# Mixture-of-experts stages in unsplit fp32: 64-row steps on two halves of the array's columns, experts ranked by count, overflow in a serial loop

### What does this kernel compute?

```python
g_idx = jnp.argmax(g_logits, axis=-1)                     # one of 4 groups
top_p, top_e = lax.top_k(softmax(e_logits_of_group), 2)   # two of its 8 experts
def expert_block(args):                                   # 128 rows of one expert
    xb, e = args
    hb = jax.nn.silu(xb @ w1[e]) * (xb @ w3[e])
    return hb @ w2[e]
y = ypad.reshape(-1, D)[dest] * weights[order][:, None]
return jnp.zeros_like(xt).at[tok].add(y)
```

### What was edited?

Weights are used as they come from memory, and each product is one plain fp32 matmul. Most steps hold 64 rows; gate and up (and the two halves of the last product) then go to the two halves of the array's columns. In f2 and f3 (plan SORTED) ten of the 32 steps hold 128 rows: experts 30 and 31, which come first, and the eight with the most tokens among the others; the chip ranks the experts by count. In f1 (plan IN_ORDER) all steps hold 64 rows. What does not fit goes to the loop behind, which now loads and computes one block after the other. Weights go through a ring of 16 pieces; 12 (f2, f3) or 16 (f1) are loaded in the routing phase. The loops over the experts are unrolled.

```diff
-MAXOV = 2 * NTA
+MAXOV = 16
+HALF = P // 2
+FIXED = (NE - 2, NE - 1)
+WIDE_AT = (4, 8, 11, 15, 18, 22, 25, 29)
+class Plan:
...
+    def wide(self, step):
+        return self.sorted and (step < len(self.fixed) or step in self.wide_at)
...
+IN_ORDER = Plan(tuple(range(NE)), ())
+SORTED = Plan(FIXED, WIDE_AT)
@@ route_phase
+            if plan.sorted:
+                pe.matmul(psI[0:NE, 192:193], run[:, n, :], tab[:, C_ONES:C_ONES + 1], start=True, stop=True).then_inc(c_mm, 1)
+                pe.wait_ge(order_done, 2)
+                pe.matmul(psI[:, 64:64 + 2 * NE], tab[0:NE, C_ONES:C_ONES + P], order[0:NE, :], start=True, stop=True
+                          ).then_inc(turn_mm, 1)
...
+                link(v.tensor_scalar(beats[0:NE, :], key[0:NE, :], mine[0:NE, 0:1], None, ALU.is_gt))
+                link(v.tensor_reduce(place[0:NE, :], beats[0:NE, :], AX.X, ALU.add))
...
@@ class Stream
+        for step in range(NE + 1):
+            if step < NE:
+                self.pieces += [(step, 0), (step, 1)]
+            if step:
+                self.pieces += [(step - 1, 4), (step - 1, 5)]
+            if step < NE:
+                self.pieces += [(step, 2), (step, 3)]
...
+        for q, (step, j) in enumerate(self.fetched[:self.n_first]):
+            sp.dma_start(self.raw[q][:, :], self.src[j][self.plan.fixed[step]]).then_inc(self.raw_in[q], 16)
@@ experts_phase, sync
+            for q in range(stream.n_first, len(stream.fetched)):
+                step, j = stream.fetched[q]
+                if q >= stream.ring:
+                    sp.wait_ge(used, stream.index[stream.fetched[q - stream.ring]] + 1)
+                if step < len(plan.fixed):
+                    src = stream.src[j][plan.fixed[step]]
+                else:
+                    e = sp.value_load(stream.perm[0:1, step:step + 1], min_val=0, max_val=NE - 1)
...
+                sp.dma_start(raw[q % stream.ring][:, :], src).then_inc(stream.raw_in[q % stream.ring], 16)
@@ experts_phase, tensor: up, a step of 64 rows
-                    mm = products(pe, out[:, :], [t[:, kk * P:(kk + 1) * P] for t in xT[q]],
-                                  [t[:, k * FF:(k + 1) * FF] for t in w[j]], kk == 0, kk == KD - 1)
+                    for k in ks:
+                        kk = 4 * half + k
+                        for z in range(2):
+                            lo = HALF * (1 - z)
+                            mm = pe.matmul(out[lo:lo + HALF, :], x[:, kk * HALF:(kk + 1) * HALF], w[z][:, k * FF:(k + 1) * FF],
+                                           start=(kk == 0), stop=(kk == KD - 1))
@@ down
+                            if wide[step]:
+                                out, lhs = py[:, half * 512:(half + 1) * 512], hT[:, kk * P:(kk + 1) * P]
+                            else:
+                                out, lhs = py[HALF * half:HALF * half + HALF, 0:512], hT[:, kk * HALF:(kk + 1) * HALF]
+                            mm = pe.matmul(out, lhs, w[:, c:c + 512], start=(kk == 0), stop=(kk == KF - 1))
@@ moe
+    first, more = (12, 4) if plan.sorted else (16, 0)
```

More of the change, by code:

```diff
@@ L58 @@
 C_FULL = C_TOK + NTA
-C_SLOT = C_FULL + NTA
-C_END = C_SLOT + NE
+C_END = C_FULL + NTA
+T_SLOT = 0
+T_FACT = T_SLOT + NE
+T_BASE = T_FACT + NE
+T_RANK = T_BASE + NE
+T_KEYS = T_RANK + NE
+T_KEYP = T_KEYS + NE
+T_END = T_KEYP + 1
 R_SCAN = 0
@@ L67, with __init__, ranks @@
 R_END = R_EYE + CH
+class Plan:
+    def __init__(self, fixed, wide_at):
+        self.fixed, self.wide_at = fixed, wide_at
+        self.sorted = len(fixed) < NE
+        self.n_wide = len(fixed) + len(wide_at) if self.sorted else 0
+    def wide(self, step):
+        return self.sorted and (step < len(self.fixed) or step in self.wide_at)
+    def ranks(self):
+        large, small = len(self.fixed), self.n_wide
+        out = list(range(len(self.fixed)))
+        for step in range(len(self.fixed), NE):
+            if self.wide(step):
+                out.append(large)
+                large += 1
+            else:
+                out.append(small)
+                small += 1
+        return out
+IN_ORDER = Plan(tuple(range(NE)), ())
+SORTED = Plan(FIXED, WIDE_AT)
 def band_at(t, length):
@@ L96, in constants @@
     c[:, C_TOK:C_TOK + NTA] = np.arange(NTA)[None, :] * P + p[:, None] + 1
-    c[:, C_FULL:C_FULL + NTA] = (np.arange(NTA)[None, :] + 1) * P
-    c[:, C_SLOT:C_SLOT + NE] = np.arange(NE)[None, :] * P + p[:, None]
+    c[:, C_FULL:C_FULL + NTA] = np.arange(NTA)[None, :] * P
+    halves = 2 * (p % HALF) + p // HALF
+    m = np.zeros((P, T_END), np.float32)
+    m[:, T_SLOT:T_SLOT + NE] = np.arange(NE)[None, :] * 2 * P + halves[:, None]
+    ranks, wide = SORTED.ranks(), np.array([SORTED.wide(i) for i in range(NE)])
+    m[:, T_FACT:T_FACT + NE] = np.where(wide, P, 2 * P)[None, :]
+    m[:, T_BASE:T_BASE + NE] = np.where(wide[None, :], p[:, None], halves[:, None])
+    m[:, T_RANK:T_RANK + NE] = np.array(ranks)[None, :]
+    keys = -np.arange(NE, dtype=np.float32)
+    for i, e in enumerate(FIXED):
+        keys[e] += (len(FIXED) - i) << 20
+    m[:, T_KEYS:T_KEYS + NE] = keys[None, :]
+    m[0:NE, T_KEYP] = keys
     for v, t in enumerate((1, 0, 3)):
@@ L1973, in _ @@
             link(v.tensor_reduce(pos[:, :, :], rank[:, :, :, :], AX.X, ALU.add))
[L1974 to L1980, removed]
+            flat = lambda z: z[:, :, :, :].rearrange("p k t e -> p (k t) e")
@@ new lines, in _ @@
+            spread = lambda row: row.unsqueeze(1).to_broadcast([P, 2 * n, NE])
+            if plan.sorted:
+                v.wait_ge(turn_mm, 1)
+                link(v.tensor_scalar(turn[:, 0:NE], psI[:, 64:64 + NE], -1.0, None, ALU.add))
+                link(v.tensor_copy(turn[:, NE:2 * NE], psI[:, 64 + NE:64 + 2 * NE]))
+                for k in range(2):
+                    link(v.tensor_tensor(tid[:, k, :, :], turn[:, 0:NE].unsqueeze(1).to_broadcast([P, n, NE]),
+                                         ef[:, k, :].unsqueeze(2).to_broadcast([P, n, NE]), ALU.is_equal))
+                    v.tensor_tensor(tid[:, k, :, :], tid[:, k, :, :], tokens, ALU.mult).then_inc(tid_done, 1)
+                link(v.tensor_tensor(flat(rank), flat(oh), spread(turn[:, NE:2 * NE]), ALU.mult))
+                link(v.tensor_reduce(spare[:, :, :], rank[:, :, :, :], AX.X, ALU.add))
+                v.tensor_copy(late[:, :, :, 0], pos[:, :, :]).then_inc(own, 1)
+                v.scalar_tensor_tensor(out=late[:, :, :, 1], in0=pos[:, :, :], scalar=float(HALF), in1=spare[:, :, :], op0=ALU.add,
+                                       op1=ALU.subtract).then_inc(own, 1)
+                link.n += 2
+                v.wait_ge(own, link.n)
+                rows = tab[:, C_IO:C_IO + P].rearrange("p (h q) -> p h q", q=HALF).unsqueeze(1).to_broadcast([P, n, 2, HALF])
+                for k in range(2):
+                    v.tensor_tensor(at[:, k, :, :].rearrange("p t (h q) -> p t h q", q=HALF), rows,
+                                    late[:, k, :, :].unsqueeze(3).to_broadcast([P, n, 2, HALF]), ALU.is_equal).then_inc(at_done, 1)
+            else:
+                rows = tab[:, C_IO:C_IO + HALF].unsqueeze(1).unsqueeze(1).to_broadcast([P, n, 2, HALF])
+                for k in range(2):
+                    v.tensor_tensor(at[:, k, :, :].rearrange("p t (h q) -> p t h q", q=HALF), rows,
+                                    pos[:, k, :].unsqueeze(2).unsqueeze(3).to_broadcast([P, n, 2, HALF]), ALU.is_equal
+                                    ).then_inc(at_done, 1)
@@ L2031 @@
 class Stream:
-    PIECES = 6
+    PER = 6
     COLS = KD * FF // 2
[L2038 to L2042, removed]
-    def first(self, sp):
-        for i in range(self.PIECES):
-            sp.dma_start(self.raw[i][:, :], self.src[i][0]).then_inc(self.raw_in[i], 16)
@@ L2050, in experts_phase, with __init__ @@
-def experts_phase(nc, name, tab, stream, n, hbuf, ybuf, R):
+    def __init__(self, s, w1, w3, w2, plan, table, first):
+        self.plan, self.table, self.n_first = plan, table, first
+        self.perm = s.sb("perm", [P, NE], I32)
+        self.raw = [s.sb(f"raw{i}", [P, self.COLS]) for i in range(first)]
+        self.raw_in = [s.sem(f"raw{i}") for i in range(first)]
+        parts = [w.rearrange("e (p k) n -> e p (k n)", p=P)[:, :, i * self.COLS:(i + 1) * self.COLS]
+                 for i in range(2) for w in (w1, w3)]
+        parts += [w2.rearrange("e (p k) n -> e p (k n)", p=P)[:, :, i * self.COLS:(i + 1) * self.COLS] for i in range(2)]
+        self.src = parts
+        self.pieces = []
+        for step in range(NE + 1):
[5 more added lines that the diff above has]
+                self.pieces += [(step, 2), (step, 3)]
+        self.index = {piece: q for q, piece in enumerate(self.pieces)}
+        known = [p for p in self.pieces if p[0] < len(plan.fixed)]
+        self.fetched = known + [p for p in self.pieces if p[0] >= len(plan.fixed)]
+        self.place = {piece: q for q, piece in enumerate(self.fetched)}
@@ new lines, in grow, with have @@
```

(293 more changed lines are left out.)

257 lines of the change are left out of this document (84 added, 173 removed).

### What did one profiled run look like?

One profiled execution on the slowest core, in us unless ns is written; L12 is line 12 of the kernel. 1 busy time (PEld: TensorE's weight loads), 2 busy tenths in 40 slices (PEclk: granted clock), 3 DMA queues, 4 the chain that ended last, 5 costly groups with the idle time before them and its releaser, 6 DMA issues. The chain is left out here.

```text
span 3680.4 us, 49719 instructions
## 1 busy us (share of the span) xinstructions
PE 3133.7 (85%) x18592; PEld 2547.0 (69%) x18592; DVE 2445.8 (66%) x2671; ACT 1928.7 (52%) x2207; POOL 635.0 (17%) x553
## 2 busy tenths in 40 slices
PE   7787967879999967769859999992998859999994
PEld 5685745668888855647648888882776748888883
DVE  3534265379999963455369999985215559999984
ACT  3312243257777752226147777763216537777762
POOL 0240000112222211001102222211004202222211
PEclk9898978889999988889969999995998979999997
DMA  4004364579999954410459999974111159999993
GB/s 127 1 9 146 109 250 164 185 271 369 371 373 370 363 212 158 154 37 2 149 215 371 374 379 383 376 288 149 46 46 29 60 188 377 370 363 366 362 346 121
DMA packets 227987, 830.59 MB, mean 226 GB/s; under 512 B 71150, under 2 KB 95598, under 8 KB 147196
## 3 DMA queue, kind: packets, MB, share of 16 engines
q1 hardware_dynamic: 187244, 733.57, 54.2%
q0 software_dynamic: 40448, 94.45, 6.9%
q10 hardware_dynamic: 144, 0.52, 0.0%
HBM read 814.46 MB, written 85.43 MB: 245 GB/s over the span
## 5 line engine op out<-in xcount | busy, mean ns | idle before, releaser
L184 DVE TENSOR_TENSOR f3e_w_lo<-f_raw,f3e_w_hi 128x2048 fp32r<-128x2048 f32 x198 | 446.7, 2285 | 5.3 <-ACT f3e_w_hi L179 5.2
L184 DVE TENSOR_TENSOR f2e_w_lo<-f_raw,f2e_w_hi 128x2048 fp32r<-128x2048 f32 x192 | 433.3, 2284 | 5.3 <-ACT f2e_w_hi L179 5.3
L184 DVE TENSOR_TENSOR f1e_w_lo<-f_raw,f1e_w_hi 128x2048 fp32r<-128x2048 f32 x192 | 433.3, 2285 | 4.7 <-ACT f1e_w_hi L179 4.7
L179 ACT ACTIVATE f3e_w_hi<-f_raw 128x2048 fp32r<-128x2048 f32 x198 | 370.8, 1909 | 0.3 <-issue 0.3
L179 ACT ACTIVATE f1e_w_hi<-f_raw 128x2048 fp32r<-128x2048 f32 x192 | 359.8, 1910 | 0.0
L179 ACT ACTIVATE f2e_w_hi<-f_raw 128x2048 fp32r<-128x2048 f32 x192 | 359.8, 1910 | 0.0
L190 PE MATMUL l_psum_acc<-l_w_hi,m_hT_hi 128*128 128x512 f32 x288 | 116.5, 405 | 29.8 <-DVE l_w_lo L184 29.8
L184 DVE TENSOR_TENSOR l_w_lo<-l_raw,l_w_hi 128x512 fp32r<-128x512 f32 x70 | 48.0, 691 | 135.8 <-ACT l_w_hi L179 135.7
L2130 POOL DMA_INDIRECT ybuf<-f3e_y,g_dst x32 | 67.8, 2120 | 341.2 <-DVE f3e_y L2336 341.2
L2130 POOL DMA_INDIRECT ybuf<-f2e_y,g_dst x32 | 67.4, 2105 | 341.6 <-DVE f2e_y L2336 331.1
L2130 POOL DMA_INDIRECT ybuf<-f1e_y,g_dst x32 | 67.8, 2117 | 338.7 <-DVE f1e_y L2336 338.7
(11 more groups left out here) (822 smaller groups left out, 8915.1 us busy)
## 6 DMA issues: line engine op xcount, KB each, us to landing
f_raw<-in_moe_w_dram SPq DMA_DIRECT2D x390, 1024.0 KB, 7.5
f_raw<-in_w_gate_dram SPq DMA_DIRECT2D x64, 1024.0 KB, 7.9
f_raw<-in_w_up_dram SPq DMA_DIRECT2D x64, 1024.0 KB, 7.4
f_raw<-in_w_down_dram SPq DMA_DIRECT2D x64, 1024.0 KB, 7.3
l_adaw<-in_ada_w_dram POOLq DMA_DIRECT2D x24, 1024.0 KB, 7.5
ybuf<-m_zeros SPq DMA_DIRECT2D x11, 2048.0 KB, 17.4
l_raw<-in_w_in_dram SPq DMA_DIRECT2D x56, 256.0 KB, 2.7
lg_adaw<-in_ada_w_dram POOLq DMA_DIRECT2D x8, 1024.0 KB, 7.2
```

What stands on the lines that cost most here:

```text
L179: return act.activation(dst, src, ACT.Copy)
L184: return v.tensor_tensor(dst, src, hi.bitcast(F32), ALU.subtract)
```

### How long did it take before?

| | |
|---|---|
| median of 3 runs | 3683.09 us (3682.85 to 3684.4) |
| span of the profiled execution | 3680.4 us |
| PE busy | 3133.7 us (85%) |
| DVE busy | 2445.8 us (66%) |
| ACT busy | 1928.7 us (52%) |
| HBM read | 814.46 MB |
| mean granted TensorE clock | 0.912 |

### What was predicted before the run?

The prediction took the DMA alone to bound the stages' middles after the change, with gains at the ends: -62 (prefetch) - 48 (tails) + 18 (ranking) = -92 us, giving 3591 us, range 3540 to 3670.

### What happened to the run time?

The edit saved 3.9% of the run time.

The changed kernel takes 3540.91 us (median of 4 runs, 3532.86 to 3543.47) against 3682.97 us (3681.44 to 3684.4): ratio 0.9612, 95% interval 0.9598 to 0.9625, so 142 us less. The profiled execution spans 3541.7 us.

What follows compares the result with a forecast made beforehand.

Steps and rivals of the forecast that it cites:

- The failed step: Middle of an experts' stage: bytes of weights unchanged, so the DMA alone sets the pace and nearly nothing is gained.
- The rivals: Experiments' other explanations of the higher rate: deeper ring raised it, or splits' memory traffic had slowed the DMA; no chance given.
- The sizes of TensorE's steps: Experts' stages: 64-row step 12 sets at 0.49 us, with transposes about 8 us; 128-row step 24, about 13 us.
- The prefetch term: Routing phases: loading 12, 12 and 16 pieces ahead takes 6 + 6 + 10 pieces from the stages, 62 us less.
- The tail term: End of each experts' stage: last expert's work shrinks from 24 to about 8 us; 16 us in three stages, 48 us.
- Ranking (+18 us): Two routings: some 20 small dependent VectorE operations and two matmuls added, estimated at 9 us each, +18 us.
- The feared extra blocks: Overflow loop: tokens past 64 make three more blocks, about 159 us, time about 3750 us; chance of slower 0.12.
- The lower clock: TensorE in the experts' stages: half idle, it runs at the lower clock, steps close to 18 us; a lesser risk.

### Why the time fell by more than was forecast

**The direction was right, the place was wrong.** The forecast was 92 us less and the kernel gained 142 us. It took the gain to lie at the ends of the three experts' stages and nearly none in their middle. It is the other way round: of 139 us between the two traces the middles gave, by estimate, about 124 us. That the time, 3540.91 us, still lies 0.9 us inside the lower end of the stated range (3540 to 3670 us) is luck: a gain that the sum had put at nothing was larger than the one that it had counted (110 us at the ends, measured about 55), and longer routing phases and a slower overflow block took about 40 us back, of which the forecast had 18.

**The failed step: "the DMA then sets the pace alone and the middle of a stage gains nearly nothing".** It read a DMA share of 0.99 at 377 GB/s as a DMA at its limit. The cause of the gain is that TensorE alone had set the pace and the DMA had some 8% in hand (377 GB/s before, 409 after): 72 matmuls started 0.2265 us apart and 12 transposes of 0.131 us make 17.88 us, and an expert took 17.87 us. The spacing stands in the timeline of f2 before:

```profile
2150.64 0.39 PE L190 MATMUL f2e_psum_up<-f2e_w_hi,f2e_xT_hi 128*128 128x512 f32 x1
2150.87 0.39 PE L191 MATMUL f2e_psum_up<-f2e_w_lo,f2e_xT_hi 128*128 128x512 f32 x1
2151.10 0.39 PE L192 MATMUL f2e_psum_up<-f2e_w_hi,f2e_xT_lo 128*128 128x512 f32 x1
...
2155.41 1.05 PE L2154 MATMUL f2e_psum_xT<-g_tab,f2e_xin 128*128 128x128 f32 x8
```

With one of the three products left out of the kernel before, and splits, buffers and transfers as they were, the rate rose from 369 to 379 to between 387 and 398 GB/s, and the kernel took 3548.19 us (one run) in place of 3683.02 us. That is nearly as much as the change gained, without plain fp32, ranking or the ring. So a DMA that is asked for less than it can move read as busy here; the bytes per time, and what the rate does when another engine is relieved, told more. In f1 the DMA does set the pace after the change, as the forecast had it, but at 404 to 410 GB/s. The Trainium skill, "Perfetto Trace Analysis", section Identifying the Most-Contended Engine, advises to judge the DMA by HBM utilization (memory bandwidth) instead of occupancy, which 16 DMA engines make misleading. The traces agree: 0.99 at 377 GB/s, 1.02 at 411 GB/s.

**The rivals.** With a ring of 8 pieces in place of 16 (and 6 loaded ahead) the middle of the stages kept 399 to 409 GB/s: queue depth didn't raise the rate. With idle work of the splits' kind back on ScalarE and VectorE, f1 kept 405 GB/s with both engines about 80% busy: such traffic doesn't hold the DMA down there. In f2 the rate fell to 365 to 380 GB/s, where TensorE waited for VectorE and for no weights, so traffic was not tested there.

**The sizes of TensorE's steps were off by almost two.** The forecast took a set of fp32 matmuls side by side as 0.49 us, from eight records in 0.98 us in an earlier phase of the kernel before. But an fp32 matmul leaves two records (512 matmuls of the code for f1's gate and up stand as 1024), so these were four matmuls, one set. Measured: 0.89 us for a matmul with 128 rows, 0.89 us for a pair on two halves of the columns. A 64-row step takes TensorE 12.25 us while pieces are in stock (the loads into the buffers that it frees go out at 792.77, 805.03 and 817.28 us), not 8. In f2, 50.6 us pass over two 64-row steps and one of 128, so at 12.25 us each the wide one takes some 26 us, not 13. Ten wide and 22 narrow ones average 16.6 us, just at the new pace of the DMA. This error cost the forecast little because the mean stayed under 17.9 us. "FP8 and Floating Point Precision" in the Trainium skill, section TensorE Precision Notes, gives true fp32 four passes; 0.89 us against 0.227 us for an fp32r matmul, a ratio of 3.9, agrees.

**The prefetch term was wrong.** The forecast took 62 us off for 22 more pieces loaded in the routing phases. With only 6 pieces loaded there, as before the change, and the same ring, the kernel takes 3529.97 us, about 11 us less than with 12 and 16. The pieces ahead fill the queue that the token stores of the routing phase use: issuing one takes 2.1 us in place of 0.39 us, and f1's routing is 13.6 us longer, against 8 us that its experts gain. (In f2 and f3, with 12 pieces, issuing takes as long, but the routing is at most 0.5 us longer than with 6; why f1 suffers more was not tested.) They also fill the ring, so the DMA idles until TensorE frees a piece. The start of f2's experts in the changed kernel shows this (windows; DMA share and GB/s stand last):

```profile
1850.00:1860.00 10.00, 10.00 (x24) 4.76 (x25) 0.00 (x0) 0.00 (x0) 0.61 (x1) 0.78 0.32 100
1860.00:1870.00 10.00, 9.10 (x23) 3.95 (x23) 0.69 (x1) 2.90 (x3) 0.00 (x0) 1.00 0.80 270
...
1890.00:1900.00 10.00, 10.00 (x34) 3.86 (x33) 1.38 (x2) 0.00 (x0) 0.00 (x0) 1.00 0.62 219
```

Two slow 128-row steps open f2 and f3. With 6 pieces loaded ahead the first 60 us of f2's experts move 5.5 MB more than here (added up from windows of 10 us), which is about five of the six pieces that this kernel had loaded before: the lead is lost. What stays open is how much the ring gives by itself; with 8 in place of 16 pieces in it, and 6 ahead, the kernel takes 30 us more.

**The tail term (16 us a stage) holds in f1 only.** The forecast had the last expert's work behind its weights shrink from 24 to 8 us. In f1 the last copy ends 5 to 10 us after the transfers do; before it was about 15 us. In f2 and f3 TensorE lags behind the weights at the end, some 17 us in f2 (2365 to 2382.6 us), as long as before (2470 to 2487.5 us), and some 18 us in f3.

**Ranking (+18 us) was somewhat too dear**: from the load of the norm's row to the first product f2's routing grew from 68.3 to 74.5 us and f3's from 54.8 to 59.9 us, 11 us in all, and with only 6 pieces loaded ahead by as much (74.0 and 60.0 us). The 13.6 us of f1, which ranks nothing, were in no term.

**Overflow.** The feared extra blocks didn't come: one block ran, in f3, as before. It is slower, 64.5 us from the scatter of the last step (3444.1 us) to the next phase's gather (3508.6 us) against 53 us; the forecast had left it as it was. The changed kernel's trace:

```profile
3447.48 3.70 SPq L2252 DMA_DIRECT2D f_raw<-in_moe_w_dram  x6
3447.63 0.29 DVE L2495 TENSOR_SCALAR f3e_at<-g_tab,g_f3rel 128x128 f32<-128x128 f32 x1 [1.22 <-issue]
...
3454.12 4.05 SPq L2248 DMA_DIRECT2D f3e_xin<-hbuf  x2
...
3469.35 7.92 PE L2385 MATMUL f3e_psum_xT<-f3e_at,f3e_xin 128*128 128x128 f32 x32 [11.54 <-DMA f3e_xin<-hbuf]
```

Its six weight pieces go out before the last two token tiles, which TensorE then awaits for 11.5 us. That this wait makes the whole difference was not tested.

**The lower clock** that the forecast named as a lesser risk didn't come: the granted clock was 0.94 to 1.0 in the middles, so mostly the level of 2.4 GHz, also in f1, where TensorE was 80 to 82% busy.

### What carries over to other kernels?

Before taking a busy DMA for the limit, add up the engine that runs beside it: if its instruction spacing alone gives the time of a step, the transfers may only be following. Count the instructions of the code against the records of the trace before pricing one of them. Loading further ahead cost more here than it gave, 13.6 us against 8 us in f1; ask what urgent transfer shares the queue, and whether the first steps free buffers fast enough for the DMA to go on.

### What was not expected of the hardware?

GpSimd's indirect gathers took 2.2 us each beside the splits and 0.95 us in the changed kernel. With idle splits put back on ScalarE and VectorE they took 1.95 us, and the scatters 2.26 us in place of 1.01 us, so it is the work on those engines that stretches them; which of the two was not separated.

The core's DMA moved 400 to 413 GB/s for hundreds of microseconds. The Trainium skill, "DMA: Bandwidth & Descriptors", section Where 436 GB/s comes from, gives 435.2 GB/s as the ceiling of the ports; the runs stay 5 to 8% below.
